# Weight slabs cast to bf16 by GpSimd DMAs instead of by ACT, in a ring of ten

### Which function is being tuned?

```
mod = silu(c) @ w_ada + b_ada      # shift1, scale1, gate1, shift2, scale2, gate2
h = rmsnorm(x) * (1 + scale1) + shift1
conf_v, conf_g, rnn_x, rnn_gate, mg_a, mg_b = split(h @ w_in)
u = causal_dwconv(conf_v * sigmoid(conf_g), width 31)
y_a = silu(layernorm(u)) @ w_conf_out
xr = causal_dwconv(rnn_x, width 4)
r, ig = sigmoid(xr @ w_rg + b_rg), sigmoid(xr @ w_ig + b_ig)    # block-diagonal
a = exp(-8 * r * softplus(-lru_lambda))
hs = scan(h_t = a_t * h_{t-1} + sqrt(1 - a_t**2) * ig_t * xr_t)
y_b = (hs * gelu(rnn_gate)) @ w_rnn_out
x = x + gate1 * ((sigmoid(mg_a) * y_a + sigmoid(mg_b) * y_b) @ w_out)
h = rmsnorm(x) * (1 + scale2) + shift2
g, v = split(causal_dwconv(h @ w_up, width 3))
x = x + gate2 * ((gelu(g) * v) @ w_down)
y = rmsnorm(x)                     # and the new states of the convs and of the scan
```

### What was edited?

The slab is loaded by a DMA that GpSimd issues, from float32 in HBM to a bf16 tile, so the transfer itself casts. The float32 buffers `WS` and the ACT operations are gone; the ring `WB` has ten buffers in place of four (20 KB of each partition for both rings before, 20 KB after), and `wget` asks for slabs up to eight ahead. The number of semaphores that a queue's DMAs rotate through rises from 10 to 12, for both queues.

```diff
-    def __init__(self, nc, n_dma_sems=10, dry=False):
+    def __init__(self, nc, n_dma_sems=12, dry=False):
...
-    NWS, NWB = 3, 4
-    WS = alloc("WS", [128, NWS, 8 * 128], F32)
+    NWB = 10
     WB = alloc("WB", [128, NWB, 8 * 128], BF16)
...
-    PF = 3
+    PF = 9
 
     def wload(m):
         key, kc, cast = wplan[m]
         src = dram[key[0]][key[1]] if len(key) == 2 else dram[key[0]][key[1], key[2]]
-        ss = m % NWS
-        P.dma("sp", WS[:, ss, 0:kc * 128], src, writes=[("ws", ss)])
-        if cast:
-            sb = m % NWB
-            if (m % 2 == 0 and cast_mode[0] != "pool") or cast_mode[0] == "act":
-                P.op("act", lambda e, ss=ss, sb=sb, kc=kc: e.activation(out=WB[:, sb, 0:kc * 128], in_=WS[:, ss, 0:kc * 128], func=AF.Copy),
-                     reads=[("ws", ss)], writes=[("wb", sb)])
-            else:
-                P.op("pool", lambda e, ss=ss, sb=sb, kc=kc: e.tensor_copy(out=WB[:, sb, 0:kc * 128], in_=WS[:, ss, 0:kc * 128]),
-                     reads=[("ws", ss)], writes=[("wb", sb)])
+        sb = m % NWB
+        P.dma("pool", WB[:, sb, 0:kc * 128], src, writes=[("wb", sb)])
```

More of the change, by code:

```diff
@@ L370, in st @@
         return ST[:, o:o + w]
-    cast_mode = ["act"]
     wreq = []
     wstate = {"emitted": 0}
-    PF = 3
+    PF = 9
     def wload(m):
@@ L403, in wget @@
             return WB[:, sb, 0:kc * 128].rearrange("p (k f) -> p k f", f=128), ("wb", sb)
-        ss = m % NWS
-        return WS[:, ss, 0:kc * 128].rearrange("p (k f) -> p k f", f=128), ("ws", ss)
+        raise ValueError(key)
     def proj(key, kc, rhs_fn, rhs_keys_fn, tiles):
@@ L536, in build_program @@
     pre_rstd = {ct.idx: rms_rstd(ct) for ct in pass_tiles(0)}
-    cast_mode[0] = "act"
     for k in range(8):
```

### Where does the old version spend its time?

One profiled execution on the slowest core, in us unless ns is written; L12 is line 12 of the kernel. 1 busy time (PEld: TensorE's weight loads), 2 busy tenths in 40 slices (PEclk: granted clock), 3 DMA queues, 4 the chain that ended last, 5 costly groups with the idle time before them and its releaser, 6 DMA issues.

```text
span 2119.5 us, 28040 instructions; the slowest of 8 cores (2104.0 to 2119.7 us)
## 1 busy us (share of the span) xinstructions
PE 1703.6 (80%) x8804; PEld 784.7 (37%) x8804; DVE 901.0 (43%) x1426; ACT 1032.1 (49%) x1578; POOL 96.3 (5%) x437
## 2 busy tenths in 40 slices
PE   2589795996369789999993789969844979999993
PEld 0245442443124344445441234424311423444441
DVE  0532113458843534443353433234496342433444
ACT  4533347468643444445543421273775445555542
POOL 2020000000000000000001000000000000000000
PEclk9999997998579789999995799979986988999996
DMA  6734332442124323333235320034312542334433
GB/s 211 213 120 138 119 91 59 120 118 58 41 80 125 92 70 114 106 100 107 84 99 155 113 89 1 4 87 129 107 54 63 140 119 76 119 120 119 118 92 119
DMA packets 71280, 216.77 MB, mean 102 GB/s; under 512 B 7856, under 2 KB 14016, under 8 KB 70752
## 3 DMA queue, kind: packets, MB, share of 16 engines
q1 hardware_dynamic: 67856, 199.26, 32.4%
q0 software_dynamic: 3280, 15.72, 2.1%
HBM read 202.76 MB, written 12.19 MB: 101 GB/s over the span
## 4 chain that ended last, share of the span: by engine, by line
PE 71%; DVE 14%; ACT 6%; issue 4%; DMA 4%; DVEq 0%; SPq 0%; POOL 0%; ACTq 0%; POOLq 0%
PE psb L414 47%; PE psb L591 11%; PE psb L852 6%; PE psb L430 3%; DVE BT L736 2%; DVE GT L524 2%; DVE GT L674 1%; DMA yT<-X 1%; DMA X<-xT 1%; DVE H L492 1%; DVE BT L723 1%; DMA WS<-w_ada 1%; DVE BT L724 1%; PE psb L512 1%; ACT SQ L511 1%
## 5 line engine op out<-in xcount | busy, mean ns | idle before, releaser
L414 PE MATMUL psb<-H,WB 128*128 128x512 bf16 (+1 forms) x4000 | 785.0, 356 | 46.0 <-DVE H L492 18.0
L414 PEld LDWEIGHTS psb<-H,WB 128*128 128x128 bf16 x4000 | 365.8, 99 | 455.9 <-issue 105.6
L385 ACT ACTIVATE WB<-WS 128x1024 bf16<-128x1024 f32 (+3 forms) x448 | 391.4, 890 | 179.0 <-PE psb L414 125.1
L591 PE MATMUL psb<-UC,DG 128*128 128x512 bf16 (+1 forms) x1240 | 242.2, 355 | 23.9 <-DVE DG L585 23.9
L504 DVE SCALAR_TENSOR_TENSOR X<-psb,MOD,X 128x512 f32<-128x512 f32 x224 | 166.1, 750 | 126.9 <-PE psb L414 110.7
L818 ACT ACTIVATE UPB<-psb 128x512 bf16<-128x512 f32 (+1 forms) x240 | 123.4, 533 | 190.4 <-PE psb L414 190.4
L857 DVE SCALAR_TENSOR_TENSOR GV<-psb,PV,FT 128x512 bf16<-128x512 f32 (+1 forms) x120 | 78.1, 669 | 311.8 <-PE psb L852 272.1
L414 PE MATMUL psb<-GV,WB 128*128 128x512 bf16 (+1 forms) x960 | 184.7, 355 | 0.0
L591 PEld LDWEIGHTS psb<-UC,DG 128*128 128x128 bf16 x1240 | 113.2, 98 | 144.2 <-issue 34.0
L852 PE MATMUL psb<-UPB,DG 128*128 128x512 bf16 (+1 forms) x720 | 141.6, 348 | 19.8 <-DVE DG L842 19.8
L512 PE MATMUL psb<-SQ,ONES 128*128 128x512 bf16 (+1 forms) x120 | 55.4, 490 | 100.3 <-ACT SQ L511 99.2
(11 more groups left out here) (117 smaller groups left out, 1293.7 us busy)
## 6 DMA issues: line engine op xcount, KB each, us to landing
WS<-w_in SPq DMA_DIRECT2D x104, 512.0 KB, 4.2
WS<-w_up SPq DMA_DIRECT2D x96, 512.0 KB, 4.4
WS<-w_ada SPq DMA_DIRECT2D x48, 512.0 KB, 4.6
WS<-w_dn SPq DMA_DIRECT2D x96, 256.0 KB, 2.8
WS<-w_ro SPq DMA_DIRECT2D x32, 320.0 KB, 4.9
X<-xT SPq DMA_DIRECT2D x17, 512.0 KB, 12.9
yT<-X POOLq DMA_DIRECT2D x17, 512.0 KB, 7.4
WS<-w_co SPq DMA_DIRECT2D x16, 512.0 KB, 4.4
```

What stands on the lines that cost most here:

```text
L385: P.op("act", lambda e, ss=ss, sb=sb, kc=kc: e.activation(out=WB[:, sb, 0:kc * 128], in_=WS[:, ss, 0:kc * 128], func=AF.Copy), reads=[("ws ...
L414: P.op("pe", lambda e, b=b, k=k, ct=ct, w=w: e.matmul(PSB[b][:, 0:ct.cn], lhsT=w[:, k, :], rhs=rhs_fn(k, ct), start=(k == 0), stop=(k == k ...
L591: P.op("pe", lambda e, ch=ch, j=j, dsl=dsl, ct=ct, b=b: e.matmul(PSB[b][:, 0:ct.cn], lhsT=DG[:, dsl, j, :], rhs=ct.halo_r(UC, ch, 30, j), ...
```

### How long did it take before?

| what | value |
|---|---|
| time, median of 3 runs | 2106.96 us |
| span of the profiled execution, slowest core | 2119.5 us |
| PE busy | 1703.6 us (80%) |
| ACT busy | 1032.1 us (49%) |
| DVE busy | 901.0 us (43%) |
| POOL busy | 96.3 us (5%) |
| mean granted TensorE clock, die 0 / die 1 | 0.895 / 0.901 |
| moved by DMA | 216.77 MB, mean 102 GB/s |
| by the hardware queue q1 / the software queue q0 | 199.26 MB / 15.72 MB |

### What did the forecast say?

TensorE was taken as the bound, busy for 1703.6 of 2119.5 us. About 65 us kept of 87.6 us of cast waits, plus perhaps 25 us, made about 90 us: from 2107 to about 2017 us, range 1960 to 2080.

### What happened to the run time?

Run time went down by 0.53%.

The changed kernel takes 2096.2 and 2096.7 us. The ratio to the kernel before is 0.9947, with a 95% interval of 0.993 to 0.9964: faster by half a per cent, some 11 us, where 90 us had been forecast.

What follows compares the result with a forecast made beforehand.

Steps and rivals of the forecast that it cites:

- Four waits of TensorE end with that cast, together 87.6 us: Cast waits in gates 29.1, modulation products 28.8, plain projections 17.3, two-slab projection 12.4 us; about 65 us kept as gain.
- the discount of a quarter: From 87.6 to about 65 us, as some waits pass to the next releaser, in the gates also ACT's and DVE's work.
- Earlier evacuations and a clock that falls less often, 25 us: Earlier evacuations in gate and normalisation stretches, and fewer clock falls with fewer TensorE gaps: perhaps 25 us more.
- The opening gains little, since the bytes are the same: First 60 us move 217 GB/s, HBM bytes read unchanged: little gain; slabs now compete with loads of X.
- 448 issues of 533 ns, landing within the lead: Added on GpSimd, about 239 us; landing 7.6 us median, 18.2 at worst, covered by nine slabs of lead.
- The rival: Casting transfers at about half rate starve opening and dense projections, costing some 130 us, ending near 2150; slower: chance 0.11.

### Why was the prediction wrong?

**Main cause.** 2017 us were forecast and 2096 us measured, because TensorE's waits for the ACT cast stood where other operands, above all those of a chain that runs over DVE, were almost as late. Taking the casts away uncovered them: of 85.3 us of cast waits on core 5, 80.1 came back as waits for what follows DVE or stands in the same queues, TensorE's time without a matmul stayed at 411.7 and 413.3 us, and the kernel gained 11 us. DVE's part is shown by making DVE's work shorter in both kernels alike: the casts' removal is then worth 28 us (opening's normalisation and width-4 convolution left out) and 58 to 61 us (the scan and its products left out too), with waits for the cast that had stayed about as long (97.6 and 91.8 us). Each alone does little: the smaller cut of DVE 18 us, the casts' removal 11 us, both together 46 us.

DVE is not the whole of it. In idle time of TensorE alone the casts' removal saved nothing with DVE's work whole, 16.7 us with the smaller cut and 32.6 us with the larger, a third of the waits; the rest of the 58 us is matmuls that took less time. The larger cut also takes away a dependency, that of the two-slab projection on the scan.

**"Four waits of TensorE end with that cast, together 87.6 us", of which 65 us were kept as gain: right as a reading, and the step that failed.** In idle time nothing was kept. A wait is put down to what came last. How much sooner the other operands had been there is in no row of that view, and the discount of a quarter, made for the gates' tanh and for DVE, was a guess. The chain of the kernel before in the gates of pass 1 (core 5, 464 to 585 us) could have warned of it:

```profile
by line: issue 12.7%; DVE GT L674 12.5%; DVE BT L736 11.7%; ACT BT L704 8.0%; DVE BT L723 6.6%; DVE HG L750 6.6%; DVE BT L724 6.1%; DVE RX L677 5.7%; ACT BT L709 5.2%; ACT BT L707 4.3%; DVE GT L671 4.0%; ACT WB L385 2.9%; PE psb L701 2.7%; 
```

Its seven DVE entries make 53.2% of the stretch and the cast (`ACT WB`) 2.9%, 3.5 us, although TensorE's waits for the cast in the same stretch add up to 8.3 + 7.2 + 2.7 = 18.2 us. The chain of the changed kernel there (core 5, 453 to 569 us), and the windows of this stretch, before and after:

```profile
by line: DVE BT L722 14.2%; DVE GT L660 13.0%; issue 11.1%; DVE BT L709 8.0%; DVE HG L736 7.9%; DVE BT L710 7.5%; PE psb L687 6.0%; DVE RX L663 5.9%; ACT BT L690 4.4%; DVE GT L657 4.2%; ACT BT L695 3.3%; ACT BT L693 2.1%; DVE BT L729 2.1%; 
```
```profile
464.20:585.00 120.80, 68.09 (x305) 28.55 (x302) 92.47 (x148) 93.13 (x137) 2.16 (x6) 0.71 0.18 59
```
```profile
453.40:569.50 116.10, 64.14 (x305) 27.83 (x303) 89.81 (x144) 77.60 (x110) 15.58 (x32) 0.72 0.25 33
```

The eight DVE entries now make 14.2 + 13.0 + 8.0 + 7.9 + 7.5 + 5.9 + 4.2 + 2.1 = 62.8%, and DVE is busy for 89.8 of the 116.1 us (77%). No engine is full there; the work passes from the projection to the width-4 convolution, the gate products, tanh and exponentials on ACT, and the scan. The waits for the tanh evacuations belong in part to DVE, since ACT itself waits there for DVE to give back its buffers:

```profile
ACT L690 <- DVE HG L736: 39.0, 4, 14.7
...
ACT BT L690 <- DVE HG L736: 25.0, 9, 10.8
```

(ACT's waits in the changed kernel, core 5; the first is that of a table load.)

**"Earlier evacuations and a clock that falls less often, 25 us": half of it came, all of it in matmuls that took less time, and it was the only gain.** TensorE's busy time fell by 13.3 us on core 5, from 1692.3 to 1679.0; earlier evacuations saved no idle time. The mean granted clock rose from 0.901 to 0.905, which would make 7.5 us (1692.3 x 0.004 / 0.905); the other 6 are not told apart.

**"The opening gains little, since the bytes are the same": right in size, but for another reason.** The modulation products ahead of the first projection were done 18 us sooner (their last one began at 61.4 instead of 79.5 us). What held the opening then was not the transfers but DVE's normalisation, 4.26 us a chunk, which ended at 81.2 instead of 86.8 us. The loads of X, with which the slabs were said to compete, took 36.2 us at the slowest against 24.7, at no cost that shows in TensorE's start on the modulation (45.2 against 46.3 us). With that normalisation left out, the convolution behind it begins at 149.6 us with the casts and at 134.6 without, 15.0 us apart instead of 6.6.

**"448 issues of 533 ns, landing within the lead": right in effect.** The issues took 527 ns, POOL's busy time grew by 235 us, and nothing waited long: of TensorE's waits for a load of `WB` only those in the modulation products show, 6.3 us on core 5. A slab landed in 4.1 us in the median there, as SyncE's slabs had before, but the slowest took 28.6 us, where 18.2 had been the worst expected; the lead is eight slabs, not nine.

**The rival, that casting transfers run at half the rate and starve the kernel: not so.** No row gave that rate or the 130 us it was to cost. With as many bytes read, the packets of both queues took 35.2% of the 16 engines' time, against 34.5% before. With the slabs brought by SyncE without any cast, in place of GpSimd's casting DMAs, the kernel takes 2089.8 us, and TensorE's waits for the scan, the tanh evacuations, the width-4 convolution and the normalised chunks are the same within 4 us each. So about 7 us, a third of a per cent, is what the two paths differ by; that kernel also has a shorter ring and waits 8.3 us longer for loads of `w_ada`, so the price of GpSimd's path alone is not shown.

With DVE busy for 43% of the span, the longest issue of a `w_in` slab took 710 ns against a median of 527. The Trainium skill, in "SBUF — State Buffer" (section "SBUF: two separate sides"), describes a way in which DVE could have held such DMAs up: while VectorE runs an operation in a two-port mode, GpSimd can't write the descriptors of its DMAs, and the transfers stand still. No stall of this kind that mattered is to be seen in this trace, which does not tell which of DVE's operations ran in such a mode.

What stays open: with normalisation, convolution and scan all left out, TensorE still waits 24.5 us in the gates and 7.1 us behind them for tanh evacuations (core 5, without the casts), and how much of the uncovered chain is ACT's own work was not taken apart. Nor were the casts' removal and the deeper ring, which came with one change, tested one by one; the kernel without any cast and with a ring of five gained no less.

### What carries over to other kernels?

A wait names the operand that came last, not the time that its removal brings; before such waits are summed into a gain, look up on the timeline when the second-last operand arrived, and count only the difference. The chain of the stretch gives a first answer: in the gates the cast stood for 3.5 us there, and for 18.2 us among the waits. Where two chains of nearly equal length meet, expect little from shortening either alone (11 and 18 us here) and more from both (46 us). A fall in another engine's busy time, here 362 us of ACT, says little about the end where other work would keep the bottleneck waiting almost as long.

### What was unexpected of the hardware?

- A casting DMA issued by GpSimd landed about as soon as a plain one from SyncE for one tensor and later for another: in the pages' medians 4.1 against 4.2 us for a slab of `w_in` and 5.7 against 4.4 us for one of `w_up`, with 512 KB read in both and 256 KB written instead of 512 KB. Up to eight slabs are asked for ahead instead of two, so these times can hold more queueing.
- TensorE's weight loads read every second bf16 word of a float32 slab in 98 to 99 ns, as long as from a packed bf16 slab. So the upper halves of float32 weights can be used in place, cut off instead of rounded, without a cast by any engine, at 2089.8 us here.
